# A two-layer decoder trunk on eight cores: band attention with four heads in each vector operation, and memory attention that shares its scaling

### What does this kernel compute?

```python
def cross_attention(qm, mk, mv):
    s = jnp.einsum('nqhd,nmhd->nhqm', q, mk).astype(jnp.float32) * (MEM_HEAD_DIM ** -0.5)
    p = jax.nn.softmax(s, axis=-1).astype(mv.dtype)
    o = jnp.einsum('nhqm,nmhd->nqhd', p, mv)
...
def band_attention(q, kk, vv, sinks, key_valid):
    s = jnp.einsum('nqkgd,njkd->nkgqj', qg, kk).astype(jnp.float32) * (HEAD_DIM ** -0.5)
    band = (kj > qi) & (kj <= qi + WINDOW)
    s = jnp.where(mask, s, -jnp.inf)
    m = jnp.maximum(jnp.max(s, axis=-1, keepdims=True), sink)
    e = jnp.exp(s - m)
    p = e / (jnp.sum(e, axis=-1, keepdims=True) + jnp.exp(sink - m))
    o = jnp.einsum('nkgqj,njkd->nqkgd', p.astype(vv.dtype), vv)
```

### What does the change do?

The eight PSUM banks become one tensor, so that an operation can run over two of them. A unit takes a pair of banks for its scores. In a band unit one predicated copy and one reduction act on four heads; the sink is written into the column ahead of the 128 folded scores, so that the maximum and the sum of the exponential, now over 129 columns, contain it; four small operations and an exponential of the sinks are dropped. Behind the transposes one product with both masks writes what two wrote. A memory unit takes the maximum of four heads in one reduction, and of its four scalings two go to DVE. The sample units take a pair of banks and use one of it.

```diff
-    banks = [chip.ps("bank%d" % i, [128, 512], F32) for i in range(8)]
+    whole = chip.ps("bank", [128, 4096], F32)
+    banks = [whole[:, 512 * i:512 * i + 512] for i in range(8)]
...
+        def score_pair():
+            lst = pools["S"]
+            i = lst[turn["S"] % len(lst)]
+            turn["S"] += 2
+            return whole[:, 512 * i:512 * i + 1024], ["ps%d" % i, "ps%d" % (i + 1)]
...
-        def scale_p(d, rows):
-            for hd, n in rows:
-                TS("pool", d["E"].ap[:, hd, 0:n], d["E"].ap[:, hd, 0:n], d["st"][:, 16 + hd:17 + hd], ALU.mult, d["E"].r(hd, (0, n)) + d["sr"], d["E"].r(hd, (0, n)))
+        def scale_p(d, rows, engs=("pool",)):
+            for k, (hd, a, n) in enumerate(rows):
+                e = d["E"].ap[:, hd, a:a + n]
+                er = d["E"].r(hd, (a, a + n))
+                TS(engs[k % len(engs)], e, e, d["st"][:, 16 + hd:17 + hd], ALU.mult, er + d["sr"], er)
...
-            above = maskb.ap[:, 0:1, :].bitcast(mybir.dt.uint16).to_broadcast([128, 2, 128])
 
             def S():
                 begin()
-                d["b"] = [bank("S"), bank("S")]
+                d["b"], d["br"] = score_pair()
+                k1 = 0 if prev else 128
                 for jj in range(2):
                     for hf in range(2):
-                        bt, br = d["b"][hf]
                         p0, p1 = 64 * hf, 64 * hf + 64
-                        k1 = 0 if prev else 128
-                        MM(bt[:, jj * 256 + k1:jj * 256 + 256], M.ap[p0:p1, c0 + jj, t0:t0 + 128], KT.ap[p0:p1, gp, k0 + k1:k0 + 256], True, True,
-                           M.r(c0 + jj, (t0, t0 + 128)) + KT.r(gp, (k0 + k1, k0 + 256)), [br])
+                        o = 512 * hf + 256 * jj
+                        MM(d["b"][:, o + k1:o + 256], M.ap[p0:p1, c0 + jj, t0:t0 + 128], KT.ap[p0:p1, gp, k0 + k1:k0 + 256], True, True,
+                           M.r(c0 + jj, (t0, t0 + 128)) + KT.r(gp, (k0 + k1, k0 + 256)), [d["br"][hf]])
 
             def soft():
-                s, sr = d["st"], d["sr"]
-                for hf in range(2):
-                    bt, br = d["b"][hf]
-                    v = bt[:, :].rearrange("p (j h r) -> p j h r", j=2, h=2)
-                    own, old = v[:, :, 1, :], v[:, :, 0, :]
-                    if prev:
-                        P.op("dve", lambda e, own=own, old=old: e.copy_predicated(out=own, mask=above, data=old), r=[br] + maskb.r(0), w=[br])
-                    else:
-                        TT("dve", own, own, maskb.ap[:, 3:4, :].to_broadcast([128, 2, 128]), ALU.add, [br] + maskb.r(3), [br])
-                    o = s[:, 2 * hf:2 * hf + 2]
-                    P.op("dve", lambda e, o=o, own=own: e.tensor_reduce(out=o, in_=own, axis=AX.X, op=ALU.max, negate=True), r=[br], w=sr)
-                TT("dve", s[:, 0:4], s[:, 0:4], nsink[:, sc:sc + 4], ALU.min, sr + ["nsink"], sr)
-                TT("dve", s[:, 8:12], s[:, 0:4], sinks[:, sc:sc + 4], ALU.add, sr + ["sinks"], sr)
-                for hf in range(2):
-                    bt, br = d["b"][hf]
-                    for jj in range(2):
-                        hd = 2 * hf + jj
-                        ACTF(d["E"].ap[:, hd, 0:128], bt[:, jj * 256 + 128:jj * 256 + 256], AF.Exp, [br] + sr, d["E"].r(hd, (0, 128)) + sr, bias=s[:, hd:hd + 1], scale=1.0,
-                             accum_out=s[:, 4 + hd:5 + hd])
-                ACTF(s[:, 12:16], s[:, 8:12], AF.Exp, sr, sr)
+                s, sr, br = d["st"], d["sr"], d["br"]
+                v = d["b"].rearrange("p (g r) -> p g r", g=4)
+                own, old = v[:, :, 128:256], v[:, :, 0:128]
+                if prev:
+                    above = maskb.ap[:, 0:1, :].bitcast(mybir.dt.uint16).to_broadcast([128, 4, 128])
+                    P.op("dve", lambda e: e.copy_predicated(out=own, mask=above, data=old), r=br + maskb.r(0), w=br)
+                else:
+                    TT("dve", own, own, maskb.ap[:, 3:4, :].to_broadcast([128, 4, 128]), ALU.add, br + maskb.r(3), br)
+                cp("dve", v[:, :, 127:128], sinks[:, sc:sc + 4].rearrange("p (g r) -> p g r", g=4), br + ["sinks"], br)
+                P.op("dve", lambda e: e.tensor_reduce(out=s[:, 0:4], in_=v[:, :, 127:256], axis=AX.X, op=ALU.max, negate=True), r=br, w=sr)
+                for hd in range(4):
+                    ACTF(d["E"].ap[:, hd, 127:256], v[:, hd, 127:256], AF.Exp, [br[hd // 2]] + sr, d["E"].r(hd, (127, 256)) + sr, bias=s[:, hd:hd + 1], scale=1.0,
+                         accum_out=s[:, 4 + hd:5 + hd])
 
             def stat():
-                s, sr = d["st"], d["sr"]
-                TT("dve", s[:, 8:12], s[:, 12:16], s[:, 4:8], ALU.add, sr, sr)
-                rcp(s[:, 16:20], s[:, 8:12], sr, sr)
-                scale_p(d, [(hd, 128) for hd in range(4)])
+                rcp(d["st"][:, 16:20], d["st"][:, 4:8], d["sr"], d["sr"])
+                scale_p(d, [(hd, 128, 128) for hd in range(4)])
 
             def T():
-                b2 = banks[PTB][:].bitcast(BF16)
+                b2 = banks[PTB].bitcast(BF16)
                 for hd in range(4):
-                    TRN(b2[:, hd * 128:hd * 128 + 128], d["E"].ap[:, hd, 0:128], identb[:], d["E"].r(hd, (0, 128)) + ["identb"], ["ps%d" % PTB])
-                for kb in range(0 if prev else 1, 2):
-                    o = 512 * kb
-                    TT("dve", d["PT"].ap[:, o:o + 512].rearrange("p (a b) -> p a b", a=4), b2[:, 0:512].rearrange("p (a b) -> p a b", a=4),
-                       maskb.ap[:, 1 + kb:2 + kb, :].to_broadcast([128, 4, 128]), ALU.mult, ["ps%d" % PTB] + maskb.r(1 + kb), d["PT"].r((o, o + 512)))
+                    TRN(b2[:, hd * 128:hd * 128 + 128], d["E"].ap[:, hd, 128:256], identb[:], d["E"].r(hd, (128, 256)) + ["identb"], ["ps%d" % PTB])
+                k0_, o = (0, 0) if prev else (1, 512)
+                nk = 2 - k0_
+                TT("dve", d["PT"].ap[:, o:1024].rearrange("p (k a b) -> p k a b", k=nk, a=4),
+                   b2[:, 0:512].rearrange("p (k a b) -> p k a b", k=1, a=4).to_broadcast([128, nk, 4, 128]),
+                   maskb.ap[:, 1 + k0_:3, :].rearrange("p k (a b) -> p k a b", a=1).to_broadcast([128, nk, 4, 128]),
+                   ALU.mult, ["ps%d" % PTB] + maskb.r((1 + k0_, 3)), d["PT"].r((o, 1024)))
...
 
             def S():
                 begin()
-                d["b"] = [bank("S"), bank("S")]
+                d["b"], d["br"] = score_pair()
                 for h in range(4):
-                    bt, br = d["b"][h // 2]
-                    MM(bt[:, (h % 2) * 256:(h % 2) * 256 + 256], M.ap[:, 12 + h, t0:t0 + 128], mkT.ap[:, h, :], True, True,
-                       M.r(12 + h, (t0, t0 + 128)) + mkT.r(h), [br])
+                    MM(d["b"][:, h * 256:h * 256 + 256], M.ap[:, 12 + h, t0:t0 + 128], mkT.ap[:, h, :], True, True,
+                       M.r(12 + h, (t0, t0 + 128)) + mkT.r(h), [d["br"][h // 2]])
 
             def soft():
-                s, sr = d["st"], d["sr"]
-                for hb in range(2):
-                    bt, br = d["b"][hb]
-                    src = bt[:, :].rearrange("p (a b) -> p a b", a=2)
-                    o = s[:, 2 * hb:2 * hb + 2]
-                    P.op("dve", lambda e, o=o, src=src: e.tensor_reduce(out=o, in_=src, axis=AX.X, op=ALU.max, negate=True), r=[br], w=sr)
-                    for jj in range(2):
-                        h = 2 * hb + jj
-                        ACTF(d["E"].ap[:, h, :], bt[:, jj * 256:jj * 256 + 256], AF.Exp, [br] + sr, d["E"].r(h) + sr, bias=s[:, h:h + 1], scale=1.0,
-                             accum_out=s[:, 4 + h:5 + h])
+                s, sr, br = d["st"], d["sr"], d["br"]
+                P.op("dve", lambda e: e.tensor_reduce(out=s[:, 0:4], in_=d["b"].rearrange("p (a b) -> p a b", a=4), axis=AX.X, op=ALU.max, negate=True), r=br, w=sr)
+                for h in range(4):
+                    ACTF(d["E"].ap[:, h, :], d["b"][:, h * 256:h * 256 + 256], AF.Exp, [br[h // 2]] + sr, d["E"].r(h) + sr, bias=s[:, h:h + 1], scale=1.0,
+                         accum_out=s[:, 4 + h:5 + h])
 
             def stat():
                 rcp(d["st"][:, 16:20], d["st"][:, 4:8], d["sr"], d["sr"])
-                scale_p(d, [(hd, 256) for hd in range(4)])
+                scale_p(d, [(hd, 0, 256) for hd in range(4)], ("pool", "dve"))
```

More of the change, by code:

```diff
@@ L696, in S @@
                 begin()
-                d["b"] = bank("S")
-                bt, br = d["b"]
+                bt, brs = score_pair()
+                br = brs[0]
+                d["b"] = bt, br
                 for h in range(4):
@@ L709, in stat @@
                 rcp(d["st"][:, 16:17], d["st"][:, 4:5], d["sr"], d["sr"])
-                scale_p(d, [(0, 256)])
+                scale_p(d, [(0, 0, 256)])
             def T():
-                b2 = banks[PTB][:].bitcast(BF16)
+                b2 = banks[PTB].bitcast(BF16)
                 for mt in range(2):
@@ L761, in stat @@
                 rcp(s[:, 16:17], s[:, 8:9], sr, sr)
-                scale_p(d, [(0, 160)])
```

(3 more changed lines are left out.)

### What did one profiled run look like?

One profiled execution on the slowest core, in us unless ns is written; L12 is line 12 of the kernel. 1 busy time (PEld: TensorE's weight loads), 2 busy tenths in 40 slices (PEclk: granted clock), 3 DMA queues, 4 the chain that ended last, 5 costly groups with the idle time before them and its releaser, 6 DMA issues.

```text
span 2968.0 us, 51782 instructions; the slowest of 8 cores (2893.8 to 2968.0 us)
## 1 busy us (share of the span) xinstructions
PE 2857.4 (96%) x18866; PEld 1791.0 (60%) x18868; DVE 975.9 (33%) x2222; ACT 519.4 (18%) x1458; POOL 423.4 (14%) x732
## 2 busy tenths in 40 slices
PE   6998999999999999999998888999999999999997
PEld 3665666666666666666665444566666666666664
DVE  2424336332313112131242568554131121312116
ACT  3222203100010000100233565330000000010013
POOL 0014211000000100001004665300001000000000
PEclk9999999999999999999998999999999999999999
DMA  7474447345361734416134312734416344162513
GB/s 187 90 127 83 72 68 120 72 79 114 73 99 30 133 67 79 73 27 116 28 69 70 65 31 33 113 66 77 77 29 113 59 86 72 30 113 43 100 30 122
DMA packets 79774, 232.64 MB, mean 78 GB/s; under 512 B 10208, under 2 KB 25184, under 8 KB 79488
## 3 DMA queue, kind: packets, MB, share of 16 engines
q0 software_dynamic: 60912, 204.83, 39.5%
q1 hardware_dynamic: 18608, 24.42, 2.7%
HBM read 424.86 MB, written 11.12 MB: 147 GB/s over the span
## 4 chain that ended last, share of the span: by engine, by line
PE 89%; DVE 4%; issue 3%; ACT 2%; POOL 1%; DMA 1%; SPq 1%; DVEq 0%; ACTq 0%; POOLq 0%
PE bank L423 88%; ACT sb_rc L429 1%; POOL sb_rc L435 1%; DMA sb_rx<-xe 1%; DVE bank L594 1%; DVE sb_st L598 1%; SPq L446 1%; DVE sb_st L432 0%; PE bank L426 0%; DVE sb_rx L432 0%; DVE sb_rc L432 0%; DVE sb_rc L438 0%; DVEq L114 0%; DVE sb_st L655 0%; DMA sb_rc<-cmk 0%
## 5 line engine op out<-in xcount | busy, mean ns | idle before, releaser
L423 PE MATMUL bank<-sb_ra,sb_rs 128*128 128x368 bf16 (+2 forms) x4672 | 814.2, 321 | 5.7 <-DVE sb_st L432 2.8
L423 PE MATMUL bank<-sb_rb,sb_rs 128*128 128x368 bf16 (+3 forms) x4176 | 717.4, 319 | 5.9 <-ACT sb_ra L429 5.5
L423 PEld LDWEIGHTS bank<-sb_ra,sb_rs 128*128 128x128 bf16 x4672 | 454.9, 99 | 272.7 <-issue 25.1
L423 PEld LDWEIGHTS bank<-sb_rb,sb_rs 128*128 128x128 bf16 x4176 | 404.5, 98 | 237.6 <-issue 13.0
L432 DVE TENSOR_TENSOR sb_rx<-sb_rx,bank 128x368 f32<-128x368 f32 (+3 forms) x768 | 407.4, 532 | 415.5 <-PE bank L423 406.7
L429 ACT ACTIVATE sb_rc<-bank 128x368 f32<-128x368 f32 (+7 forms) x346 | 157.4, 455 | 1816.5 <-PE bank L423 1812.6
L423 PE MATMUL bank<-sb_rb,sb_rc 128*128 128x368 bf16 (+3 forms) x2575 | 441.4, 318 | 0.1
L423 PE MATMUL bank<-sb_ra,sb_rc 128*128 128x368 bf16 (+2 forms) x2304 | 403.4, 316 | 0.0
L423 PEld LDWEIGHTS bank<-sb_rb,sb_rc 128*128 128x128 bf16 x2576 | 251.9, 98 | 145.4
L423 PEld LDWEIGHTS bank<-sb_ra,sb_rc 128*128 128x128 bf16 x2304 | 225.4, 98 | 126.5
L432 DVE TENSOR_TENSOR sb_rb<-sb_rc,bank 128x368 bf16<-128x368 f32 (+2 forms) x180 | 91.1, 507 | 593.8 <-PE bank L423 592.2
(11 more groups left out here) (106 smaller groups left out, 1359.6 us busy)
## 6 DMA issues: line engine op xcount, KB each, us to landing
sb_rc<-w_up POOLq DMA_DIRECT2D x43, 512.0 KB, 7.6
sb_rs<-w_down POOLq DMA_DIRECT2D x42, 512.0 KB, 6.3
sb_rs<-w_gate POOLq DMA_DIRECT2D x40, 512.0 KB, 6.4
sb_rs<-conv_w_in POOLq DMA_DIRECT2D x36, 512.0 KB, 6.2
sb_rc<-w_gate POOLq DMA_DIRECT2D x31, 512.0 KB, 6.6
sb_rs<-w_up POOLq DMA_DIRECT2D x28, 512.0 KB, 7.7
sb_rc<-w_down POOLq DMA_DIRECT2D x24, 512.0 KB, 6.9
sb_rs<-w_out_a POOLq DMA_DIRECT2D x32, 320.0 KB, 4.2
```

The costliest lines, as they stand in the source:

```text
L423: P.op("pe", lambda e: e.matmul(out, lhsT=lhsT, rhs=rhs, start=start, stop=stop), r=r, w=w)
```

### What were the times without the change?

| | |
|---|---|
| median of 3 runs | 2967.61 us (2967.03 to 2968.75) |
| profiled execution, its time | 2969.65 us |
| span of the slowest core (core 2) | 2968.0 us |
| spans of the cores with sample tokens (even) | 2964.1 to 2968.0 us |
| spans of the others (odd) | 2893.8 to 2896.9 us |
| TensorE busy | 2857.4 us, 96% |
| DVE, ACT, GpSimd busy | 33%, 18%, 14% |
| one small DVE operation on 4 columns of statistics | 162 to 163 ns, reciprocal 177 |
| exponential of 128x4, for the sinks | 205 ns |
| copy of 128x1024 bf16 from PSUM by DVE | 684 ns |
| scaling of 128x128 bf16 on GpSimd | 602 ns |

### What was expected?

The prediction took TensorE as the bound, not quite getting its work where the change acts. 14 us from layer 1's attention and 2 us from layer 0's made 16 us in all: 2952 us, between 2936 and 2965.

### What happened to the run time?

The edit saved 1.8% of the run time.

The kernel after takes 2915.16 us, the median of 4 runs, against 2968.18 us for the kernel before in the same comparison: a ratio of 0.9818, 95% interval 0.9801 to 0.9835. It is 53 us faster, 1.8%. The forecast was 2952 us, between 2936 and 2965.

What follows compares the result with a forecast made beforehand.

Steps and rivals of the forecast that it cites:

- main term, 14 us: Layer 1's attention: about 40% of TensorE's 34.9 us of idle time would be won, 14 us.
- The danger that the forecast named: Joint reduction and two scalings in DVE's queue delay evictions, TensorE waits, clock falls: about 2975 us; slower had chance 0.08.
- The joint reduction of a memory unit: Memory units: they wait about 0.5 us longer for a joint reduction.
- Sharing the scalings: Memory units: two of four scalings of 919 ns go to DVE, 1.8 us less in the chain.
- 2 us for layer 0's attention: Layer 0's attention, where TensorE idles 10.5 us of 200: a gain of 2 us.
- Little of this is on the path: Band units: of 38 us of DVE freed, little by itself is on the path; DVE is busy 182 of 260 us.
- the shorter chain from scores to scaled weights: Band units: about 0.45 us shorter ahead of the exponentials and 0.37 behind, against GpSimd waits of 0.44 us each.
- The durations: Band units: joint copy 690 ns, reduction 690, double mask product about 690.
- 34.9 us of idle time: Layer 1's attention: TensorE is busy 225.13 of 260 us, so 34.9 us are idle.
- The clock: Layer 1's attention: granted clock 0.94, worth some 15 us; it may give back more or nothing, no gain put on it.

### Why was the prediction wrong?

The forecast was faster, and it was; the size was wrong, 16 us against 53. The main cause of the outcome is DVE's in-order queue around the attention of layer 1. On the core that ends last, 56 us earlier, the band units gave 30 us, of which one added DVE operation that nothing waits for takes back 16.9; the memory units gave 10 us because a reduction no longer holds the queue up, and another 8 to 9 us because two of four scalings moved from GpSimd to DVE; the rest is layer 0's, mostly clock.

**The stretch was cut too late.** The forecast took its main term, 14 us, as 40% of TensorE's idle time from 1640 us on. The memory units of layer 1, with the sample units between them, run from 1580 to 1640 us on an even core. TensorE idled 13.6 us there, at a granted clock of 0.86. The change took this stretch from 60.4 to 41.4 us, 19 us that the sum did not hold. The danger that the forecast named, evictions held up by the joint reduction and by DVE's two scalings, did not come: TensorE's waits for DVE's copies in this stretch fell from 2.0 to 1.0 us.

**The joint reduction of a memory unit was given the wrong sign.** The forecast counted it as 0.5 us of delay. Before, the second of two reductions wrote the same buffer of statistics as the first two exponentials on ACT, and stood up to 2.3 us in DVE's queue behind ACT, with evictions and copies behind it. The profile before showed it: the reduction of 128x512 had 52.1 us of idle time ahead of it, 20.6 of them behind ACT, and the forecast used only its mean duration of 690 ns. With nothing but the two reductions put ahead of the exponentials, the kernel before went from 60.4 to 50.4 us in that stretch, as much as the joint reduction gives without DVE's scalings (49.9 us). A count of operations can't explain that, since it was the same. The Trainium skill says under "VectorE: DVE Perf Modes", Rules for kernel authors, that with chained DVE operations one should lessen their count and not the semaphores. In the band this trace agrees: copy, reduction and mask product in two halves each cost 6.9 us more. In the memory units it was a wait for another engine that cost the time, and moving it alone brought 10 us at the same count.

**Sharing the scalings was rightly seen, and its gain was put in the wrong layer.** Four on GpSimd take 3.62 us, and the transposes waited some 0.6 us for each pair. The forecast's sum had 2 us for layer 0's attention and nothing for the stretch of these units in layer 1. Two of four on DVE and nothing else, in the kernel before, brought about 8 us (2959.5 us): 6.6 to 8.0 us in layer 1's memory units on the even cores, while layer 0's took 137 us on each, within what they took before. Each of the two repairs uncovers the other wait: with the scalings shared DVE's reduction waited 14.0 us for ACT, and with the order changed the transposes still waited 6.2 us for GpSimd.

**"Little of this is on the path" failed for the band.** The forecast read DVE as busy 182 of 260 us and took that for slack; it counted only on the shorter chain from scores to scaled weights against TensorE's waits for GpSimd, and these stayed at 12.0 us. Yet in the second half of the band DVE ran almost without a break: copy, reduction, small operations and evictions followed one another with gaps of about 0.1 us between dependent ones, 33.6 of 40.0 us busy and 0.9 us in waits that the trace lists, while TensorE had 249 matmuls. After, the same matmuls took 31.6 us with TensorE busy for 30.9, and DVE waited 3.2 us. A reduction of 810 ns added to each unit of the kernel after, on which nothing depends, cost 16.9 of the band's 30.0 us, and the kernel took 2932.6 us. That an operation off the chain does this shows the queue: it took back 0.53 us for each us by which DVE's busy time in the band grew (31.7 us). Operations on the chain did not clearly cost more over the whole band: the sinks in operations of their own took back 11.0 us for 16.7 us of DVE, 0.66, and the three joint operations in halves 6.9 us for 14.7, 0.47 (2930.1 and 2923.6 us). Within those 249 matmuls they did: they cost all of their time, the added operation two thirds. The durations were estimated well (690, 690, 690 ns; measured 695, 695, 678). Under "Perfetto Trace Analysis", Optimizing Scalar/DVE Operations, the Trainium skill gives DVE about 125 ns of overhead for each operation on PSUM and says that grouping helps if the engine is saturated. This trace agrees: two predicated copies of 421 ns became one of 695, 147 ns less.

**Idle time was taken for the whole of what could be won.** In the band TensorE's idle time fell from 34.4 to 18.8 us, so the 14 us forecast for it came about, but by luck, as the path named for it was not the one. The other 14.4 of the 30.0 us came out of TensorE's busy time (225.1 to 210.7 us), an estimated 4 of them by the clock (0.94 to 0.95). In those 249 matmuls, at full clock in both kernels, busy time fell from 34.3 to 30.9 us. So 34.9 us of idle time was not a ceiling; why the same matmuls count as busy for longer where TensorE waits often is not shown.

**The clock was given nothing.** The granted clock is at 1.2 GHz in short pieces and else at 2.4: 0.86 over the 60.4 us of layer 1's memory units makes some 17 us at 1.2 GHz. Most pieces came right behind waits of TensorE; between 1680 and 1690 us of the kernel before, for one, it was busy for 7.49 us, and over the next 10 us the clock was 0.66. By the mean granted clock of the three stretches (layer 0's memory units, layer 1's, the band) it cost 0.06 x 140.1 + 0.14 x 60.4 + 0.06 x 259.5 = 32 us before, and 0.01 x 131.6 + 0 + 0.05 x 229.5 = 13 us after. Some 19 us of the 56 came this way on this core. In layer 1's memory units the clock rose as the waits went, to 0.94 with only the scalings shared, 0.97 with only the order of the reductions changed and 1.00 in the kernel after; in the band it hardly moved. In layer 0 nearly all of the 8.5 us is clock (0.94 to 0.99), and this part is not steady: the other even cores had 0.96 there before, and in other runs with the same memory units as after that stretch took between 131.5 and 134.8 us on the same core.

**What stays open.** The sinks put back, and the three joint operations cut in halves, each alone, take back 17.9 of the band's 30.0 us, although together they hold all of DVE's difference (31.4 of 31.6 us). Part of the rest may be noise, as the clock is not steady: over the even cores of all runs the band took 254.7 to 261.0 us with the units of before, 226.5 to 230.9 with those of after, 240.5 to 242.0 with the sinks put back and 234.7 to 238.6 with the halves. But in the 249 matmuls at full clock they make 5.8 of 8.4 us too. That the rest appears only when both are undone would fit TensorE being the limit after the change, with room for a little more DVE work, but no kernel with both undone and the new memory units was run, and no run undid the pairs of PSUM banks alone. How much of the sinks' cost is DVE's time and how much the longer chain through ACT is not settled either.

### What carries over to other kernels?

Read the idle column of the engine that feeds the bottleneck, and not only its durations: a queue that is busy for 70% on average can be the limit in the half of a stage where it counts, and an in-order engine that stands behind a shared small buffer holds up everything behind it. Where a helper names one buffer for several statistics, issue all writers of one engine before the first reader on another, as here, or perhaps give them separate names, which no run here tried. Start the stretch to be summed at the first unit that the change touches, and price the clock of a stretch that waits often.

### What was not expected of the hardware?

The scaling of 128x256 bf16 took GpSimd 936 ns and DVE 400 ns (two in a row 0.70 us), so that moving two of four cost DVE little: 11.4 us of busy time in all. A reduction of 128x640 bf16 from SBUF took 810 ns, beside 695 ns for 128x516 f32 from PSUM. And 249 matmuls at full clock showed 34.3 us of busy time in one kernel and 30.9 in the other.
